# Issuing the modulation-weight load between the two weight-panel loads of a pair, in a two-layer diffusion trunk

## What was changed

In the gate-and-up loop SyncE issues the load of the modulation chunk (`between()`) after the gate panel's load and ahead of the up panel's, instead of after both. In the down loop it issues it after the first of the two panels instead of after both. The waits of each load stay with the load. Nothing changes on the other engines.

```diff
                     def gate_up(i, between):
                         load(i * 2 + p0, 0, KD, gu[:, :, span(i * P + h * KC * P, P)])
+                        between()
                         load(i * 2 + (p0 + 1), 1, KD, gu[:, :, span(i * P + (DFF + h * KC * P), P)])
-                        between()
...
                     def down(i, between):
                         for r in range(2):
                             load(i * 2 + (p0 + r), r, KC, dn[:, h * KC:(h + 1) * KC, span(i * (2 * P) + r * P, P)])
-                        between()
+                            if r == 0:
+                                between()
```

## What the kernel has to compute

```python
for i in range(DEPTH):
    mx = (jax.nn.silu(c) @ ada_w[i] + ada_b[i]).reshape(B, 1, N_MOD, D_MODEL)
    mc = (jax.nn.silu(c_ctx) @ ada_w[i] + ada_b[i]).reshape(N_MOD, D_MODEL)
    x = x + 0.5 * mx[:, :, 2] * swiglu(modulate(rms_norm(x, norm_g[i, 0]), mx[:, :, 0], mx[:, :, 1]),
                                       ffn_w_gu[i, 0], ffn_w_down[i, 0])
...
def swiglu(h, w_gu, w_down):
    u = h @ w_gu
    return (jax.nn.silu(u[..., :D_FF]) * u[..., D_FF:]) @ w_down
```

## The kernel as it stood

| what | value |
|---|---|
| time, median of 3 runs | 2826.38 us (2825.83 to 2830.93) |
| profiled execution: time, span | 2825.83 us, 2824.0 us |
| PE busy | 2677.1 us (95%) |
| DVE, ACT, POOL busy | 1468.0 (52%), 783.7 (28%), 883.3 us (31%) |
| DMA queue q1 | 255.87 MB, 30.1% of 16 engines |
| chain that ended last | PE 63%, issue 19%, DVE 8%, POOL 5%, ACT 4% |
| mean granted TensorE clock | 0.977 |

### Profiler output for the unedited kernel

The page is one execution under the profiler, slowest core; times in us unless marked ns, Lnnn a source line. Parts: engine busy times, 40 slices in busy tenths (PEclk is TensorE's granted clock), DMA queues, the critical chain, the costliest instruction groups (busy, mean ns, idle before and its releaser), DMA issues.

```text
span 2824.0 us, 40068 instructions
## 1 busy us (share of the span) xinstructions
PE 2677.1 (95%) x15151; PEld 2490.8 (88%) x15151; DVE 1468.0 (52%) x2479; ACT 783.7 (28%) x1053; POOL 883.3 (31%) x367
## 2 busy tenths in 40 slices
PE   5999999999989899999999999999998887899998
PEld 4999999999958899999998999999987775778887
DVE  5666466565373766556657234323258886432233
ACT  3221122222163322111122221111235665332222
POOL 0233232322332232322232333222324443344442
PEclk9999999999999999999999999999999988999999
DMA  6444333422301244334431223222211112233332
GB/s 211 120 127 126 96 119 119 128 81 73 111 24 31 75 134 122 114 99 125 128 116 55 62 64 113 68 65 64 75 37 57 52 52 66 63 95 102 88 103 80
DMA packets 413089, 256.87 MB, mean 91 GB/s; under 512 B 6653, under 2 KB 405846, under 8 KB 413014
## 3 DMA queue, kind: packets, MB, share of 16 engines
q1 hardware_dynamic: 413014, 255.87, 30.1%
HBM read 252.70 MB, written 4.25 MB: 91 GB/s over the span
## 4 chain that ended last, share of the span: by engine, by line
PE 63%; issue 19%; DVE 8%; POOL 5%; ACT 4%; DMA 0%; SPq 0%; POOLq 0%; DVEq 0%; ACTq 0%
PE pair_b L1695 29%; PE pair_a L1695 29%; POOL w_lo L711 5%; DVE ada_sums L1126 1%; DVE h_lo L1277 1%; DVE decay L1655 1%; PE pair_c L1763 1%; DVE decay L1653 1%; PE pair_r L2027 1%; DVE gate_i L1649 1%; PE pair_a L1685 1%; DVE root L1647 1%; ACT root L1066 1%; ACT decay L1064 1%; PE pair_c L2009 1%
## 5 line engine op out<-in xcount | busy, mean ns | idle before, releaser
L711 POOL TENSOR_TENSOR w_lo<-raw,w_hi 128x1024 fp32r<-128x1024 f32 (+3 forms) x302 | 814.8, 2699 | 1740.0 <-ACT w_hi L822 1740.0
L822 ACT ACTIVATE w_hi<-raw 128x1024 fp32r<-128x1024 f32 (+3 forms) x302 | 337.1, 1117 | 1202.2 <-PE pair_b L1695 649.7
L1166 DVE TENSOR_TENSOR work_g<-work_s,pair_b 128x768 f32<-128x768 f32 (+1 forms) x88 | 78.1, 888 | 662.8 <-PE pair_b L1695 499.2
L1126 DVE SCALAR_TENSOR_TENSOR ada_sums<-ada_raw,cvec,ada_sums 128x256 f32<-128x256 f32 x896 | 394.8, 514 | 0.0
L1695 PE MATMUL pair_a<-h_hi,w_hi 128*128 128x384 f32 x1312 | 340.0, 340 | 14.1 <-POOL w_lo L711 14.0
L1695 PE MATMUL pair_a<-h_lo,w_hi 128*128 128x384 f32 x1312 | 334.8, 336 | 0.0
L1695 PE MATMUL pair_a<-h_hi,w_lo 128*128 128x384 f32 x1312 | 334.7, 336 | 0.0
L1695 PE MATMUL pair_b<-h_hi,w_hi 128*128 128x384 f32 x1168 | 296.7, 335 | 0.0
L1695 PE MATMUL pair_b<-h_hi,w_lo 128*128 128x384 f32 x1168 | 296.6, 334 | 0.0
L1695 PE MATMUL pair_b<-h_lo,w_hi 128*128 128x384 f32 x1168 | 296.4, 334 | 0.0
L1695 PEld LDWEIGHTS pair_a<-h_hi,w_hi 128*128 128x128 f32 x1312 | 234.5, 189 | 26.3 <-issue 15.9
(11 more groups left out here) (290 smaller groups left out, 4270.9 us busy)
## 6 DMA issues: line engine op xcount, KB each, us to landing
raw<-in_ffn_w_gu_dram SPq DMA_DIRECT2D x176, 512.0 KB, 3.8
ada_raw<-in_ada_w_dram SPq DMA_DIRECT2D x64, 1024.0 KB, 5.1
raw<-in_ffn_w_down_dram SPq DMA_DIRECT2D x64, 704.0 KB, 4.6
raw<-in_rg_w_in_dram SPq DMA_DIRECT2D x20, 512.0 KB, 3.7
ada_first<-in_ada_w_dram SPq DMA_DIRECT2D x4, 2048.0 KB, 14.9
raw<-in_ab_w_in_dram SPq DMA_DIRECT2D x16, 512.0 KB, 4.0
raw<-in_rg_w_out_dram SPq DMA_DIRECT2D x8, 640.0 KB, 4.5
raw<-in_ab_w_out_dram SPq DMA_DIRECT2D x8, 512.0 KB, 4.3
```

Of the source, the lines that this page charges most:

```text
L711: nc.gpsimd.tensor_tensor(wl[:, par, 0:kt * P], raw[:, par, 0:kt * P], wh[:, par, 0:kt * P].bitcast(F32), ALU.subtract).then_inc(split_rea ...
L822: nc.scalar.activation(wh[:, par, 0:kt * P], raw[:, par, 0:kt * P], ACT.Copy).then_inc(hi_done, 1)
L1126: step = nc.vector.scalar_tensor_tensor(out=sums[v], in0=tiles(k), scalar=c_k, in1=sums[v], op0=ALU.mult, op1=ALU.add)
L1166: nc.vector.tensor_tensor(gbuf[:, 0, 0:W], sbuf[:, 0, 0:W], up, ALU.mult)\
```

## Timing with the edit

The edit cost 0.53% of the run time.

| | before | after |
|---|---|---|
| time, median (lowest to highest) | 2826.39 us (2825.83 to 2830.93) | 2843.01 us (2839.61 to 2844.36) |
| profiled execution, span | 2824.0 us | 2839.8 us |
| chain that ended last, PE / issue / POOL | 63% / 19% / 5% | 52% / 28% / 7% |

The ratio is 1.0053, 95% interval 1.0038 to 1.0067: the change makes the kernel slower by 16.6 us.

The account below looks back on a forecast made before the run. The prediction took TensorE to bound the loops the change touches. It added opening waits of 2.0 and 0.2 us and 0.9 us for stretched low parts: 2826.4 + 2.0 + 0.2 + 0.9 = 2829.5 us, range 2826.0 to 2836.0.

Parts of the forecast that it names:

- the place: Gate-and-up and down loops: steady pairs and down loops have room, opening pairs are tight, with 2.0 us at the first.
- the landing: Steady gate-and-up pair: up panel lands about 7.3 us after the chunk's issue, 5.1 for chunk, some 2.2 for panel.
- what the low part costs when the panel is late: Gate-and-up pairs: low part takes 2.4 to 2.8 us; 0.9 us allowed in all for running beside VectorE's sums.
- the waits by lateness: Opening pairs: TensorE waits 2.0 us in the first FFN, 0.2 in the second, about zero at two half-stage openings.
- The rival for a faster kernel: Where TensorE waits for sums or a low part: sums end 2 us sooner, kernel near 2820 us; faster 0.03.

## Looking back

### Why the prediction was wrong

**The cause.** The changed kernel took 2843.01 us against 2826.39 because in three opening pairs of the gate-and-up stages the up panel's load goes out behind VectorE's sums over the previous chunk and behind the 1 MB transfer of the next one. Its low part then starts late, in the middle of VectorE's next sums, and takes 5.5 us instead of 2.4. TensorE stood 3.0, 2.4 and 3.0 us for that panel's low part, and after the two longer waits it came back at the lower clock level. Those places cost 4.82, 2.68 and 6.02 us, 13.52 of 15.8 us between the profiled spans. With the old order kept in the first three pairs of each gate-and-up stage, the kernel took 2830.40 us (ratio 1.0006, 0.9996 to 1.0015). With the wait for the sums kept but only an eighth of the chunk ahead of the panel it took 2829.15 us (1.0005, 0.9995 to 1.0014). So the loss needs the transfer ahead of the panel; the wait for the sums alone doesn't do it.

**Right: the place.** The prediction said that the steady pairs and down loops have room and the opening pairs are tight. The change of the gate-and-up loop alone took 2840.67 us, that of the down loop alone 2830.62, and between the three steps the changed kernel keeps the old period of 17.23 us.

**Right: the landing.** It put the up panel 7.3 us after the chunk's issue; it was taken 7.05 us after (chunk issued at 93.83, panel taken at 100.88).

**Wrong: what the low part costs when the panel is late.** This is the step that failed. The sum took 2.4 us for the low part, named a row of the kernel before in which one took 6.09 us beside the sums, and allowed 0.9 us in all for that, as if it were chance. But a panel behind the chunk lands just after the chunk does, and the chunk's landing is what lets VectorE's sums start. The prediction took it that VectorE starts them after its own earlier work, not on the transfer. That holds in the steady pairs and at the middle one of the three places; at the two others VectorE waited 0.63 and 0.56 us for the chunk. At all three the sums began 2.8 us ahead of the low part, so the change puts the two side by side by its order. The low parts took 5.55, 5.54 and 5.58 us, and each ended 2.20 to 2.21 us after the sums' end: of its 2.4 us of work, GpSimd had 2.2 left when VectorE was done. That is 3.1 to 3.2 us more in each of three places, where 0.9 us was allowed for all of them. With the sums held back behind the low part, it took 2.38, 2.41 and 2.40 us in the three pairs, with the panel taken as late (7.0 to 7.1 us after the chunk's issue), and all three steps went. That kernel as a whole still took 2840.67 us: it lost 6.7 us at the start of the second FFN's down stage instead, and its profiled execution 5.9 us in the second mixer, which the change doesn't touch.

The Trainium skill, "SBUF — State Buffer", section "SBUF: two separate sides", says that VectorE and GpSimd share a pair of ports as an exclusive lock. By that section of the Trainium skill, a VectorE instruction in a two-port mode or with two SBUF inputs takes it, or a GpSimd instruction; the one that starts first has it for its whole length, and the other is fully blocked. The traces agree on the blocking: a low part that begins inside the sums ends 2.2 us after them, and in a steady pair it is VectorE's copy that is held for 2.38 us, until the low part ends. They differ on its length: the low part was held not for one VectorE instruction but for the rest of a run of fourteen, 3.3 us.

**Wrong: the waits by lateness.** The 2.0 us forecast for the first opening came from a low part ending at 105.2 against pair_a at 103.2. In the changed kernel the preceding gate panel's low part was the one that was held (6.06 us) and the sums beside it kept 5.62 us instead of 7.77, so chunk and panel went out earlier against TensorE. Unstretched the panel would have been ready at 104.42, 0.2 us ahead of pair_a's end. The second FFN's opening (0.2 us forecast) and the first FFN's second half (zero forecast) made waits of 3.0 and 2.4 us.

**Missing: the clock.** The sum priced a wait at its length. After the two waits of 3.0 us the granted clock was 0.54 over 3.4 us and 0.50 over 3 us, the lower of its two levels (1.2 of 2.4 GHz), and the steps were 1.8 and 3.0 us longer than the waits. After the wait of 2.4 us it stayed at 1.00, and the step was only 0.3 us longer. What it adds isn't fixed: with the gate-and-up part changed alone, the same third wait of 3.0 us made a step of 4.67 us instead of 6.02.

**The rival for a faster kernel** (sums that end sooner shorten TensorE's waits, 2820 us) did not come. The split of g did get shorter (1545 ns from 1876 on average), but TensorE waits for sums only 2.2 us in 4 waits before and 2.1 us in 3 after. (The split of g is VectorE's last step on the product of gate and up.)

**What stays open.** Which of the two engines is held when sums and a low part meet goes both ways in these traces: for the same pair of the first FFN 7.77 us of sums with 2.52 of low part before, 5.62 with 6.06 after. With the sums held back and only the gate-and-up part changed, stretched sums and a panel taken 8.9 us after the chunk's issue brought a wait of 3.6 us back without a stretched low part, and the runs spread from 2833 to 2872 us. So the stretch explains the changed kernel's profiled waits, but the condition that the runs isolate is the panel's place behind the 1 MB transfer. Of the 15.8 us, 1.64 were there at the first pair, and 0.6 lie scattered; no cause is claimed for them. The lag at the first pair was 0.03 us in the trace of the changed kernel with the sums held back and 3.21 us in that with the old order in the opening pairs, which took 2830.40 us, so it does not go with the loss.

### What to carry to other kernels

When a load is moved behind another one, look at what the landing of that other one starts: its consumer will run just when the late load's consumer needs to, and if these are VectorE and GpSimd, price the later one at nearly its full duration after the end of the earlier one (here 2.2 of 2.4 us). A second load that only keeps a slack buffer full can still be critical in the first pairs of a stage, where the producer chain has not yet run ahead; take the slack there, not in the steady pair. If a large transfer has to go early, a small first piece ahead of the critical load and the rest behind it keeps the order and costs nothing here (2829.15 us).

### What the runs showed of the hardware that was not expected

- A GpSimd subtraction that began in the middle of fourteen short VectorE steps in a row (475 ns each by the median, overlapping, 5.62 us in all) was held to the end of the row, not for one step: it took 5.54 to 5.58 us instead of 2.4.
- TensorE waits of 3.0 us were followed by 3 us and more at the lower clock level and one of 2.4 us was not; the first kind cost 4.8 and 6.0 us in all, the second 2.7. The length of the single wait doesn't decide it. In the changed kernel with the sums held back, a wait of 1.9 us, which ended 2.8 us after one of 1.0 us, was followed by 0.50 from 1168 to 1170 us; in the one with only the gate-and-up part changed and the sums held back, 0.50 from 1175 to 1178 us followed a wait of 1.6 us.
